# Products on centred, scaled input in the last feed-forward stage, with the deviation applied to the results

### Which function is being tuned?

```python
def modulate(x, m, slot):
    return x * (1.0 + m[:, :, 3 * slot + 1]) + m[:, :, 3 * slot]

def swiglu_ffn(h, w_in, w_out):
    a = h @ w_in                       # (384, 1024) @ (1024, 5632)
    return (jax.nn.silu(a[..., D_FF:]) * a[..., :D_FF]) @ w_out

# in run_trunk, for each layer l
        x = layer_norm(DEEPNORM_ALPHA * x + m[:, :, 5] * y, ln_g[l, 1], ln_b[l, 1])
        y = swiglu_ffn(modulate(x, m, 2), ffn_w_in[l, 1], ffn_w_out[l, 1])
        x = layer_norm(DEEPNORM_ALPHA * x + 0.5 * m[:, :, 8] * y, ln_g[l, 2], ln_b[l, 2])
```

### What does the change do?

For the sixth stage alone, the input of the products becomes the centred residual times (1 + scale) times the norm's gain, without the division by the deviation; that is split into high part (ScalarE) and low part (GpSimd). The shift, which is the same for all tokens of a group, is carried as two further columns, so products have 386 columns. Squares and the sums of squares go on beside; the two variance matmuls stand behind the first three weight blocks. The results are multiplied by the reciprocal deviation on VectorE, and the shift's products are added in the SiLU's bias and in the last multiplication. The residual's own normalising and storing is done inside the first pair, and the copy and turning of the late modulation group move behind parts of it.

```diff
 NT = T // P
+TW = T + 2
+LATE = (5,)
...
-            h_hi = sb("h_hi", [P, KC, T], F32R, region)
-            h_lo = sb("h_lo", [P, KC, T], F32R, region)
+            h_hi = sb("h_hi", [P, KC, TW], F32R, region)
+            h_lo = sb("h_lo", [P, KC, TW], F32R, region)
...
+            def lower_centred(s):
+                norm = norm_of(s)
+                for o in range(KC):
+                    pool.wait_ge(h_hi_ready, KC * (s + 1) + o + 1)
+                    if o == 0:
+                        pool.tensor_tensor(h_lo[:, :, T:TW], h_shift[:, :, :], h_hi[:, :, T:TW].bitcast(F32), ALU.subtract)
+                    pool.wait_ge(h_ready, KC * (s + 1) + o + 1)
+                    pool.tensor_tensor(h_lo[:, o, 0:T], h_full[:, o % 4], h_hi[:, o, 0:T].bitcast(F32), ALU.subtract).then_inc(h_lo_ready, 1)
+                    if o in (3, 5, 7):
+                        j = o // 2
+                        pool.wait_ge(squared, KC * norm + o + 1)
+                        if j > 1:
+                            pool.wait_ge(sum_g, 3 * norm + j - 1)
+                        pool.tensor_tensor(square[:, 1], square[:, 1], square[:, 3], ALU.add).then_inc(sum_g, 1)
...
-                sum_squares(norm_of(s))
+                if s + 1 in LATE:
+                    lower_centred(s)
+                else:
+                    sum_squares(norm_of(s))
...
+            def centred_norm(s):
+                norm = norm_of(s)
+                act.wait_ge(folded, 3 * s + 3)
+                act.activation(h_hi[:, :, T:TW], h_shift[:, :, :], ACT.Copy)
+                for o in range(KC):
+                    act.wait_ge(centred, KC * norm + o + 1)
+                    for g, a, b in GROUPS:
+                        last = act.activation(h_hi[:, o, a:b], r[:, o, a:b], ACT.Copy, scale=h_scale[:, o, g:g + 1])
+                    last.then_inc(h_hi_ready, 1)
+                    if o >= 4:
+                        act.wait_ge((sum_v, sum_g)[o % 2], 3 * norm + o // 2 - 1)
+                    act.activation(square[:, o if o < 2 else 2 + o % 2], r[:, o], ACT.Square).then_inc(squared, 1)
+                act.wait_ge(var_added, norm + 1)
+                act.activation(rstd[:, :], var_ps[:, 0:T], ACT.Sqrt, bias=eps[:, :]).then_inc(dev_ready, 1)
+
+            def store_x(s, o):
+                act.wait_ge(normed, KC * s + o + 1)
+                n = (s // 3 * 3 + s % 3) * KC + o
+                act.activation(x[:, o], r[:, o], ACT.Identity, scale=params[:, COL_LNG + n:COL_LNG + n + 1],
+                               bias=params[:, COL_LNB + n:COL_LNB + n + 1]).then_inc(x_ready, 1)
...
-                    with act.Fori(0, FC // 2) as i:
+                    def in_pair(i, done=()):
                         for q in range(2):
-                            act.wait_ge(unit_used, u0 + 4 * i + 2 * q + 2)
-                            act.activation(silu_g[:, q], bank[2 + q][:, 0:T], ACT.Silu).then_inc(silu_ready, 1)
+                            if s in LATE:
+                                act.wait_ge(scaled, 2 * g0 + 4 * i + 2 * q + 1)
+                                for g, a, b in GROUPS:
+                                    last = act.activation(silu_g[:, q, a:b], silu_g[:, q, a:b], ACT.Silu, bias=shift_g[:, q, g:g + 1])
+                                last.then_inc(silu_ready, 1)
+                            else:
+                                act.wait_ge(unit_used, u0 + 4 * i + 2 * q + 2)
+                                act.activation(silu_g[:, q], bank[2 + q][:, 0:T], ACT.Silu).then_inc(silu_ready, 1)
                             act.wait_ge(act_ready, f0 + 2 * i + q + 2)
                             act.activation(act_hi[:, ds(2 * i + q, 1)], act_full[:, ds(q, 1)], ACT.Copy).then_inc(act_hi_ready, 1)
                             for j in range(2):
                                 upper_w(u0 + 4 * i + 2 * q + j + RING, 2 * q + j, i + (u0 // RING + 2))
+                            for o in done[4 * q:4 * q + 4]:
+                                store_x(s - 1, o)
+
+                    g0 = FC * late_before(s)
+                    if s in LATE:
+                        in_pair(0, range(KC))
+                    with act.Fori(int(s in LATE), FC // 2) as i:
+                        in_pair(i)
...
+            def centred_norm(s):
+
+                norm = norm_of(s)
+                fold(s)
+                dve.wait_ge(folded, 3 * s + 3)
+                dve.wait_ge(mean_ready, s + 1)
+
+                def add_squares(j):
+                    dve.wait_ge(squared, KC * norm + 2 * j + 1)
+                    if j > 1:
+                        dve.wait_ge(sum_v, 3 * norm + j - 1)
+                    dve.tensor_tensor(square[:, 0], square[:, 0], square[:, 2], ALU.add).then_inc(sum_v, 1)
+
+                for o in range(KC):
+                    dve.tensor_tensor(r[:, o], r[:, o], mean_ps[:, 0:T], ALU.subtract).then_inc(centred, 1)
+                    if o >= 4:
+                        dve.wait_ge(h_lo_ready, KC * (s + 1) + o - 3)
+                    dve.wait_ge(centred, KC * norm + o + 1)
+                    for g, a, b in GROUPS:
+                        last = dve.tensor_scalar(h_full[:, o % 4, a:b], r[:, o, a:b], h_scale[:, o, g:g + 1], None, ALU.mult)
+                    last.then_inc(h_ready, 1)
+                    if o in (4, 6):
+                        add_squares(o // 2 - 1)
+                add_squares(3)
+                lower_w(UNIT0[s] + UNITS[s] - 1 + RING, (UNIT0[s] + UNITS[s] - 1) % RING)
                 dve.wait_ge(dev_ready, norm + 1)
                 dve.reciprocal(rstd[:, :], rstd[:, :]).then_inc(rstd_ready, 1)
                 dve.wait_ge(rstd_ready, norm + 1)
...
-                    def in_pair(pair, taken=(), group=None, half=0):
+                    f0, g0 = FC * ffns[s], FC * late_before(s)
+                    def in_pair(pair, taken=(), group=None, half=0, centred=()):
                         for q in range(2):
                             if group is not None:
                                 for k in IN_SLICES[half + q]:
                                     gather_slice(group, k)
                                 if half + q == 5:
                                     copy_mod(group)
-                            if q:
+                            if q and s not in LATE:
                                 for g in taken:
                                     store_mod(g)
-                            dve.wait_ge(silu_ready, f0 + 2 * pair + q + 1)
-                            dve.tensor_tensor(act_full[:, q], silu_g[:, q], bank[q][:, 0:T], ALU.mult).then_inc(act_ready, 1)
+                            if s in LATE:
+                                dve.wait_ge(unit_used, u0 + 4 * pair + 2 * q + 2)
+                                dve.tensor_copy(shift_g[:, q], bank[2 + q][:, T:TW])
+                                dve.tensor_tensor(silu_g[:, q], bank[2 + q][:, 0:T], rstd[:, :], ALU.mult).then_inc(scaled, 1)
+                                dve.tensor_copy(shift_u[:, q], bank[q][:, T:TW])
+                                dve.tensor_tensor(act_full[:, q], bank[q][:, 0:T], rstd[:, :], ALU.mult).then_inc(scaled, 1)
+                                dve.wait_ge(scaled, 2 * g0 + 4 * pair + 2 * q + 2)
+                                dve.wait_ge(silu_ready, f0 + 2 * pair + q + 1)
+                                for g, a, b in GROUPS:
+                                    last = dve.scalar_tensor_tensor(act_full[:, q, a:b], act_full[:, q, a:b], shift_u[:, q, g:g + 1],
+                                                                    silu_g[:, q, a:b], ALU.add, ALU.mult)
+                                last.then_inc(act_ready, 1)
+                            else:
+                                dve.wait_ge(silu_ready, f0 + 2 * pair + q + 1)
+                                dve.tensor_tensor(act_full[:, q], silu_g[:, q], bank[q][:, 0:T], ALU.mult).then_inc(act_ready, 1)
                             dve.wait_ge(act_hi_ready, f0 + 2 * pair + q + 1)
                             dve.tensor_tensor(act_lo[:, ds(2 * pair + q, 1)], act_full[:, ds(q, 1)],
                                               act_hi[:, ds(2 * pair + q, 1)].bitcast(F32), ALU.subtract).then_inc(act_lo_ready, 1)
                             for j in range(2):
                                 lower_w(u0 + 4 * pair + 2 * q + j + RING, 2 * q + j)
+                            for o in centred[4 * q:4 * q + 4]:
+                                dve.tensor_tensor(r[:, o], r[:, o], rstd[:, :], ALU.mult).then_inc(normed, 1)
+                            if s in LATE:
+                                for g in taken:
+                                    (store_mod if q else copy_mod)(g)
 
                     taken = mod_late[s - 1] if s else ()
-                    for g in taken:
-                        copy_mod(g)
-                    in_pair(0, taken)
+                    if s not in LATE:
+                        for g in taken:
```

(80 more changed lines are left out.)

2 lines of the change are left out of this document (removed).

### What does the profiler show before the change?

One profiled execution on the slowest core, in us unless ns is written; L12 is line 12 of the kernel. 1 busy time (PEld: TensorE's weight loads), 2 busy tenths in 40 slices (PEclk: granted clock), 3 DMA queues, 4 the chain that ended last, 5 costly groups with the idle time before them and its releaser, 6 DMA issues.

```text
span 1814.8 us, 28312 instructions
## 1 busy us (share of the span) xinstructions
PE 1742.4 (96%) x10641; PEld 1662.0 (92%) x10641; DVE 1239.2 (68%) x1914; ACT 796.1 (44%) x1305; POOL 321.0 (18%) x299
## 2 busy tenths in 40 slices
PE   5999999998999999999999999999999999999997
PEld 3999999798789999998999998999988978999996
DVE  3777777899577776877778678778455557444434
ACT  1333332788654444226444325556533335444321
POOL 1100011488320000111000014444221031000000
PEclk8999999999999999999999999999999999999998
DMA  8666677242136665763767674343100032444541
GB/s 296 197 204 203 183 219 210 59 142 68 61 102 193 197 205 164 234 201 104 213 205 209 185 211 117 94 104 105 30 15 12 13 96 65 129 130 118 161 123 50
DMA packets 370271, 255.49 MB, mean 141 GB/s; under 512 B 9747, under 2 KB 350339, under 8 KB 370179
## 3 DMA queue, kind: packets, MB, share of 16 engines
q1 hardware_dynamic: 369392, 253.94, 47.1%
q10 hardware_dynamic: 787, 0.32, 0.1%
HBM read 251.60 MB, written 2.62 MB: 140 GB/s over the span
## 4 chain that ended last, share of the span: by engine, by line
PE 82%; DVE 7%; POOL 4%; ACT 3%; issue 2%; SPq 1%; DMA 0%; POOLq 0%; DVEq 0%; ACTq 0%
PE bank L1717 24%; PE bank L1719 23%; PE bank L1718 23%; POOL conv L660 4%; PE bank L1947 2%; SPq L514 1%; PE bank L1959 1%; PE bank L1748 1%; ACT diag L1032 1%; DVE rstd L1173 1%; DVE r L1163 1%; DVE w_lo L1104 1%; PE bank L1928 1%; DVE h_full L1169 1%; PE bank L1794 1%
## 5 line engine op out<-in xcount | busy, mean ns | idle before, releaser
L1717 PE MATMUL bank<-h_hi,w_hi 128*128 128x384 f32 x1920 | 650.4, 339 | 11.0 <-POOL h_lo L641 3.0
L1719 PE MATMUL bank<-h_hi,w_lo 128*128 128x384 f32 x1920 | 643.4, 335 | 0.0
L1718 PE MATMUL bank<-h_lo,w_hi 128*128 128x384 f32 x1920 | 643.1, 335 | 0.0
L778 ACT ACTIVATE w_hi<-w_raw 128x1024 fp32r<-128x1024 f32 x336 | 344.5, 1051 | 322.7 <-PE bank L1719 303.0
L1104 DVE TENSOR_TENSOR w_lo<-w_raw,w_hi 128x1024 fp32r<-128x1024 f32 x308 | 386.3, 1278 | 128.6 <-ACT w_hi L778 127.1
L1717 PEld LDWEIGHTS bank<-h_hi,w_hi 128*128 128x128 f32 x1920 | 361.5, 188 | 24.7 <-issue 12.7
L1718 PEld LDWEIGHTS bank<-h_lo,w_hi 128*128 128x128 f32 x1920 | 361.8, 188 | 0.3
L1719 PEld LDWEIGHTS bank<-h_hi,w_lo 128*128 128x128 f32 x1920 | 361.4, 188 | 0.0
L1115 DVE SCALAR_TENSOR_TENSOR mod_raw<-mod_raw,cond 128x1024 f32<-128x1024 f32 x210 | 264.6, 1301 | 1.3 <-DMA mod_raw<-in_w_mod 0.3
L1717 PE MATMUL bank<-act_hi,w_hi 128*128 128x384 f32 x704 | 237.9, 338 | 0.0
L1719 PE MATMUL bank<-act_hi,w_lo 128*128 128x384 f32 x704 | 236.7, 336 | 0.0
(11 more groups left out here) (358 smaller groups left out, 1809.3 us busy)
## 6 DMA issues: line engine op xcount, KB each, us to landing
w_raw<-in_ffn_w_in SPq DMA_DIRECT2D x176, 512.0 KB, 4.6
mod_raw<-in_w_mod SPq DMA_DIRECT2D x132, 512.0 KB, 4.4
w_raw<-in_ffn_w_out SPq DMA_DIRECT2D x64, 448.0 KB, 4.1
w_raw<-in_ffn_w_out SPq DMA_DIRECT2D x32, 512.0 KB, 4.6
w_raw<-in_dn_w_in SPq DMA_DIRECT2D x32, 512.0 KB, 4.0
w_raw<-in_cv_w SPq DMA_DIRECT2D x24, 512.0 KB, 4.0
mod_early<-in_w_mod SPq DMA_DIRECT2D x12, 512.0 KB, 9.7
w_raw<-in_dn_w_out SPq DMA_DIRECT2D x8, 512.0 KB, 4.4
```

Of the source, the lines that this page charges most:

```text
L778: act.activation(w_hi[:, slot], w_raw[:, slot], ACT.Copy).then_inc(w_hi_ready, 1)
L1717: pe.matmul(ps, w_hi[:, w_slot, k], a_hi, start=start, stop=False)
L1718: pe.matmul(ps, w_hi[:, w_slot, k], a_lo, start=False, stop=False)
L1719: return pe.matmul(ps, w_lo[:, w_slot, k], a_hi, start=False, stop=stop)
```

### What were the times without the change?

| | before |
|---|---|
| time, median of 3 | 1816.36 us |
| profiled execution, its own time | 1816.48 us |
| its span in the trace | 1814.8 us |
| TensorE busy | 1742.4 us (96%) |
| VectorE busy | 1239.2 us (68%) |
| ScalarE busy | 796.1 us (44%) |
| GpSimd busy | 321.0 us (18%) |
| share of TensorE in the chain that ended last | 82% |

### Faster or slower?

New time over old: 1.0040, so close to no change.

The kernel after takes 1823.31 us (median of five runs, 1821.81 to 1825.97) against 1816.36 us before: 1.0040 of the time, with a 95% interval of 1.0029 to 1.0052. It is slower by 7 us; the forecast was 1819.2 us. The profiled executions differ by as much: their spans are 1821.6 and 1814.8 us.

What follows compares the result with a forecast made beforehand. TensorE was taken to bound the kernel before and after: 0.8 us (later second pair) + 1.5 (half clock) + 0.9 (columns) = 3.2 us; allowing for a slightly better early start, 1819.2 us, range 1815.5 to 1823.5.

Steps and rivals of the forecast that it cites:

- products would start about ten microseconds earlier: Sixth stage's first product: needing only centred input, TensorE starts at about 1512 instead of 1521.78, ten microseconds earlier.
- the first three blocks: Sixth stage's first pair: 72 products at about 0.176 us last 12.6 us, plus about 1.5 us at half clock, until 1526.
- variance, root and reciprocal: After the first three blocks: variance product, root and reciprocal, the last alone 2.55 us, done at 1530.6.
- The way named as the strongest to be clearly slower: Sixth-stage start: GpSimd's eleven passes run half as long again beside VectorE, delaying the variance some 5 us: 1824.
- four normalisations and a copy of the modulation row: Before the sixth stage's second pair: about 2.8 us behind the weight splits; the pair begins near 1540, 0.8 us later.
- idle time would bring the half clock to the second pair: Sixth stage's second pair: after about 8 us idle, some 3 us run at half speed, costing 1.5 us.
- The two columns: Sixth stage's products: two more columns on 1056 matmuls at full clock cost about 0.9 us.
- the added scaling of later pairs: Sixth stage's later pairs: some 1.4 us of added scaling fits the slack ahead of the next weights.

### Why was the prediction right or wrong?

The forecast was 1819.2 us, 2.8 us more than before; measured were 7 us more. Its likeliest case was a change within 0.2% (0.48 against 0.37 for slower). The step that failed was leaving the matmuls of the other stages out of the sum: it counted only from the sixth stage's second pair of weight blocks on, put the two further columns at about 0.9 us on that stage's products, and took the layout that makes room for them as free, without a reason.

The main cause is that layout. With longer rows of the input tiles, and weights 128 bytes higher because of them, the input products start further apart in all six stages: every 175.5 ns in place of 173.4 ns in the third stage, which the change does not otherwise touch, at the same granted clock of 1.00 and with no more waiting. With the longer rows alone, put into the kernel before, it took 1825.7 us against 1816.6 us. With the rest of the change alone, rows of the old length and no further columns (so that the shift is missing from the results), it took 1818.1 us against 1817.2 us, no difference that could be measured. In the profiled spans the kernel after stands 6.8 us above the one before, and with the old layout 0.7 us above.

That it is the place of the rows against the tiles behind them is shown by two pads of the same 128 unused bytes, put into the kernel before: behind the rows, 1828.1 us and 176.0 ns; ahead of both, 1815.0 us and 173.4 ns. Of those tiles an input product reads the weight blocks alone, and its spacing is the same whether or not another engine or a DMA is at work beside it (176.0 ns with the pad behind the rows), which leaves the weight blocks; how the chip couples the two is not shown.

The steps inside the rearranged stretch, counted from the first centring (VectorE's first subtraction of the mean behind the fifth stage):

- That products would start about ten microseconds earlier, 3.1 us after the mean, was right: 3.2 us.
- That the first three blocks would then end some 17 us after the centring was nearly right (16.5 us) for a wrong reason. Beyond the products themselves 1.5 us were put to a half clock, but the clock stayed at 1.00. Some 0.6 us came instead, 0.4 us of it at one place where TensorE waited for GpSimd's low part of the last chunk: VectorE's scaling of a chunk takes 0.55 us alone and 0.65 to 1.58 us beside GpSimd's subtractions and sums, so that rows came late.
- That variance, root and reciprocal would be done 21.7 us after the centring was right: 21.5 us. The way named as the strongest to be clearly slower, GpSimd's passes half as long again and the variance some 5 us later, did not come: its eight subtractions took 0.87 to 1.20 us each. The kernel is slower for another reason.
- That four normalisations and a copy of the modulation row stand before the second pair was wrong, and cost the forecast 3.2 us at this place (0.8 us later than before forecast, 2.4 us earlier measured). VectorE splits the weights ahead of the normalisations; TensorE's wait of 5.25 us ended with the weights. And the late modulation group belongs to an earlier stage: the list that the sixth stage takes from is empty, so there was nothing to copy or turn. The description of the change, which has this copy and turning move, is wrong there.
- That idle time would bring the half clock to the second pair was right, and mis-sized: after a wait of 5.25 us, not 8, 15 products start about 0.32 us apart, and the first 48 take 10.9 us in place of 8.5 us, 2.4 us where 1.5 were counted.
- The two columns were mis-sized: a product with 386 columns takes 1.7 ns more than one with 384 in the same layout (177.2 against 175.5 ns), twice the 0.83 ns that the forecast's 0.9 us comes to for each. Why is not shown.
- That the added scaling of later pairs fits the slack was right: TensorE has no wait between the second pair and the last output.

The forecast thus erred in both directions: 3.2 us too much at the second pair, near 2 us too little for the half clock and the columns, and the rest, some 5 us too little, for the layout, of which 4.4 us had come together before the first centring. That the measured time still lies inside the stated range, 0.2 us below its upper end, is owed to errors of opposite sign; no step of the forecast led there.

### What carries over to other kernels?

A change of a tile's row length is a change to every matmul that reads the tile, and one that moves the tiles behind it as well; before counting columns, work out how the moving rows lie against the weight blocks before and after, and read the spacing of the matmuls in a stage that the change leaves alone. If it differs there at the same clock, test the layout by itself, with a pad and no new work. An early start of products, in turn, pays only as far as the next thing that they need: here the weights of the second pair wait for the activation of the first, and so for the deviation, and of 9.6 us of earlier start 2.4 us were left, which the half clock after the idle time took back.

### What did the runs show of the hardware?

TensorE's spacing of equal matmuls is not a constant. With 384 columns of type fp32r and TensorE busy throughout at 2.4 GHz, input products started every 173.4 ns with rows and weight blocks a multiple of 512 bytes apart (three kernels), every 176.0 ns with rows of the same 1536 bytes and the weights 128 bytes off, every 175.5 ns with rows of 1544 bytes and every 174.9 ns with rows of 1600 bytes. What in the chip couples the two is not shown, nor whether 512 is the number that counts.

The Trainium skill, page "SBUF — State Buffer", section "SBUF: two separate sides", says that TensorE never waits on anyone on the engine side, and a table under it (in "A bandwidth-pool intuition that's wrong (but worth ruling out)") gives weight loads a second, independent read port. The trace agrees that no other engine holds TensorE up: in the kernel with the pad behind the rows the products start every 176.0 ns with other engines at work and without. But the spacing does depend on how rows and weights lie. That TensorE's two reads hold each other up would explain it; no run shows it.

The output products change between two spacings in the course of a stage. In the third stage of the kernel before the first 350 or so of 528 take 173.3 ns and the rest 176.7 ns; in the kernel after all take 173.3 ns; in the kernel with the new order of work and the old row length the first 350 or so take 176.7 ns and the rest 173.3 ns, with the same places of activations and weights against one another as in the kernel after. The change falls behind the sixteenth output unit (354 products), where TensorE turns a group of modulation values in between. So how a run of products is entered seems to count as well as where the tiles lie; what sets it is open.

VectorE's scaling (one tile in SBUF, per-partition factors; two instructions, of 128 and 256 columns) was stretched from 0.55 to as much as 1.58 us while GpSimd worked on two tiles in SBUF. Every instruction of it that ran beside one of GpSimd's ended 0.08 to 0.15 us after that one. The other way round, GpSimd's last sum of squares began inside VectorE's splitting of weights and ended 0.87 us after it, as long as GpSimd's shortest subtraction takes in all:

```profile
1527.28 1.89 DVE L1166 TENSOR_TENSOR w_lo<-w_raw,w_hi 128x1024 fp32r<-128x1024 f32 x1
...
1528.04 1.99 POOL L670 TENSOR_TENSOR square<-square 128x384 f32<-128x384 f32 x1
```

The same section of the Trainium skill's page "SBUF — State Buffer" says that GpSimd shares a pair of ports with certain VectorE operations and that whichever starts first holds the pair for its whole instruction. The trace agrees that the later one is held until the earlier one ends; where the two start together, as the scaling at 1514.98 that takes 1.38 us beside a subtraction of 1.01 us from 1514.99, the starts do not tell which was first.
